# An fp32 modulation with raw tiles as the stationary side, in an eight-core transformer block on Trainium2

## The edit

The 16 early tiles are no longer rounded or split. The raw fp32 tile is the stationary side, and the silu columns, two wide, are the moving side; the sums land as columns in one PSUM entry. A raw buffer is freed by the tile's last product. The row copies and the small column products are gone. Token tiles are loaded behind tiles 1, 4, 7 and 10, and four turned token tiles are made on TensorE behind tile 13.

```diff
     def add_modulation(name, tiles):
         tile[name], entry[name] = len(last), add.entries
-        for i in range(tiles):
-            done = i % GROUP == GROUP - 1 or i == tiles - 1
-            last.append(add.entries if done else None)
-            add.entries += done
+        last.extend([None] * (tiles - 1) + [add.entries])
+        add.entries += 1
...
-FIRST_TOKENS = {2: (0,), 6: (1,), 10: (2,), 13: (3,)}
-FIRST_SQUARES = {2: 0, 6: 1, 10: 2, 13: 3}
+FIRST_TOKENS = {1: (0,), 4: (1,), 7: (2,), 10: (3,)}
+TURNED_EARLY, TURNED_BEHIND = 4, 13
...
         def taken(n):
 
-            return (summed, n - N_W + 1) if n >= N_W else lo_done(n)
+            if n >= N_W:
+                return summed, n - N_W + 1
+            return tile_done(n) if is_direct(n) else lo_done(n)
...
-            def modulation(name, first, last):
-
-                for i in range(first, last):
-                    n, e = TILE[name] + i, ENTRY[name] + i // GROUP
-                    weights(n)
-                    if i % GROUP == 0:
-                        need(pe, freed[e % RING], e // RING)
-                    dst = ps[0:4, e % RING, i % GROUP * P:(i % GROUP + 1) * P]
-                    for k in range(KT):
-                        w_parts = tile(n, k)
-                        mm(dst, cs_pair[:, k, :], w_parts[0], start=k == 0, stop=False)
-                        ins = mm(dst, cs_pair[:, k, :], w_parts[1], start=False, stop=k == KT - 1)
-                    ins.then_inc(full if LAST[n] is not None else m_done, 1)
...
+            def modulation(i):
+
+                n, e = TILE["early"] + i, ENTRY["early"]
+                pe.wait_ge(*loaded(n))
+                for k in range(KT):
+                    ins = mm(ps[:, e % RING, 2 * i:2 * i + 2], raw(n)[:, k, :], cs[:, k, :], start=k == 0, stop=k == KT - 1)
+                ins.then_inc(full if LAST[n] is not None else m_done, 1)
...
-            groups = 2 * KT // GROUP
-            for q in range(groups + 1):
-                if q < groups:
-                    modulation("early", GROUP * q, GROUP * (q + 1))
-                if q:
-                    pe.wait_ge(*drained(ENTRY["early"] + q - 1))
-                    modulation_columns("early_cols", mrow_early, GROUP * (q - 1), GROUP * q)
-
-
-            for t in range(TURN_AHEAD):
+            pe.wait_ge(cond_ready, 1)
+            for i in range(2 * KT):
+                modulation(i)
+                if i == TURNED_BEHIND:
+                    pe.wait_ge(consts, 3)
+                    for t in range(TURNED_EARLY):
+                        turn_input(t)
+
+
+            for t in range(TURNED_EARLY, TURN_AHEAD):
                 turn_input(t)
...
             def hi_split(n):
 
-                if n >= N_W:
+                if n >= N_W or is_direct(n):
                     return
...
-            for n in range(2 * KT):
-                if n < 2 * KT - AHEAD:
-                    hi_split(n + AHEAD)
-                if n in FIRST_SQUARES:
-                    act.wait_ge(first_in[FIRST_SQUARES[n]], 16)
-                    square(FIRST_SQUARES[n])
...
+            for chunk in range(len(first_in)):
+                act.wait_ge(first_in[chunk], 16)
+                square(chunk)
```

More of the change, by code:

```diff
@@ L164, in add_modulation @@
         tile[name], entry[name] = len(last), add.entries
-        for i in range(tiles):
-            done = i % GROUP == GROUP - 1 or i == tiles - 1
-            last.append(add.entries if done else None)
-            add.entries += done
+        last.extend([None] * (tiles - 1) + [add.entries])
+        add.entries += 1
     add.entries = 0
     add_modulation("early", 2 * KT)
-    add("early_cols", tiles=0)
     for j in range(KT):
@@ L275, with is_direct @@
 BUFFER, BEFORE = buffers()
+def is_direct(n):
+    return n < TILE["c", 0]
 def by_pool(n):
+    if is_direct(n):
+        return None
     if n >= TILE["a", 0]:
@@ L290 @@
 LO_COUNT = [sum(q == LO_POOL[n] for q in LO_POOL[:n + 1]) for n in range(N_W)]
+HI_COUNT = [sum(q is not None for q in LO_POOL[:n + 1]) for n in range(N_W)]
 def need(eng, sem, count):
@@ L342, in layer @@
         cs = keep_t("cs", [P, KT, 2])
-        add_pair = keep_t("add_pair", [4, 2])
         sums = keep_t("sums", [P, SLOTS, P])
@@ L371, in layer @@
         h_lo = keep_t("h_lo", [P, KT, HW], F32R)
-        mrow_early, cs_pair = scoped(("mrow_early", [4, 2 * KT * P], F32), ("cs_pair", [P, KT, 4], F32R))
         short = (("z_hi", [P, KT, WIN], F32R), ("z_lo", [P, KT, WIN], F32R), ("c_sb", [P, 2, WCOLS], F32),
@@ L422, in layer @@
             "cond_in par_in rows_in rows_out bc_in xw_in fin_in y_out")
-        first_in = [sem(f"first_in{j}") for j in range(len(FIRST_SQUARES))]
+        first_in = [sem(f"first_in{j}") for j in range(len(FIRST_TOKENS))]
         x_in_done = [None, sem("x_in_done1"), sem("x_in_done2")]
@@ L430, in layer @@
         freed = [sem(f"freed{b}") for b in range(RING)]
-        consts, cond_ready, cond_hi, cond_lo, add_ready, mod_ready = sems(
-            "consts cond_ready cond_hi cond_lo add_ready mod_ready")
+        consts, cond_ready, mod_ready = sems("consts cond_ready mod_ready")
         sumsq, rms, x_scaled, x_turned, x_lo, x_ht, dup_ready = sems(
@@ L550, in weights @@
             def weights(n):
-                pe.wait_ge(hi_ready, n + 1)
+                pe.wait_ge(hi_ready, HI_COUNT[n])
                 pe.wait_ge(*lo_done(n))
@@ L629, in turn_input @@
                 ins.then_inc(x_turned, 1)
-            pe.wait_ge(cond_lo, 1)
-            pe.wait_ge(add_ready, 1)
-            pe.wait_ge(consts, 2)
-            groups = 2 * KT // GROUP
-            for q in range(groups + 1):
-                if q < groups:
-                    modulation("early", GROUP * q, GROUP * (q + 1))
-                if q:
-                    pe.wait_ge(*drained(ENTRY["early"] + q - 1))
-                    modulation_columns("early_cols", mrow_early, GROUP * (q - 1), GROUP * q)
-            for t in range(TURN_AHEAD):
+            pe.wait_ge(cond_ready, 1)
[6 more added lines that the diff above has]
+            for t in range(TURNED_EARLY, TURN_AHEAD):
                 turn_input(t)
@@ L910, in hi_split @@
                     before -= WS
-                if before >= (TILE["a", 0] if n >= TILE["a", 0] else 0):
+                if before >= (TILE["a", 0] if n >= TILE["a", 0] else TILE["c", 0]):
                     act.wait_ge(*tile_done(before))
@@ L1221, in lo_split @@
             def lo_split(n):
-                if n >= N_W or LO_POOL[n]:
+                if n >= N_W or LO_POOL[n] is not False:
                     return
-                dve.wait_ge(hi_ready, n + 1)
+                dve.wait_ge(hi_ready, HI_COUNT[n])
                 vec.tensor_tensor(slots(n)[1], gates_raw(n), slots(n)[0].bitcast(F32),
@@ L1256, in round_tokens @@
                 vec.tensor_tensor(lo, h, hi.bitcast(F32), ALU.subtract).then_inc(x_lo, 1)
[L1258 to L1266, removed]
             scale_tokens(0)
             dve.wait_ge(par_in, 32)
-            e = ENTRY["early_cols"]
+            e = ENTRY["early"]
             dve.wait_ge(full, e + 1)
@@ L1780, in lo_split @@
                     return
-                pool.wait_ge(hi_ready, n + 1)
+                pool.wait_ge(hi_ready, HI_COUNT[n])
                 width = LO_PART if n < TILE["a", 0] else KT
@@ L1807, in _ @@
                                       pattern=[[sign, P]], channel_multiplier=-sign))
[L1808 to L1811, removed]
+            for i in range(len(FIRST_TOKENS)):
+                inverse_root(i)
             lo_split(TILE["c", 0])
```

## The program it belongs to

```python
mod_x = (jax.nn.silu(c) @ ada_w[l] + ada_b[l]).reshape(-1, 6, D_MODEL)[:, :, None, :]
mod_c = (jax.nn.silu(c_ctx) @ ada_w[l] + ada_b[l]).reshape(6, D_MODEL)

hx = _modulate(x, norm1_g[l], mod_x[:, 0], mod_x[:, 1])    # rmsnorm(x) * (1 + scale) + shift
hc = _modulate(ctx, norm1_g[l], mod_c[0], mod_c[1])
px = hx @ w_in[l]
pc = hc @ (w_in[l][:, :CTX_COLS] if last else w_in[l])
...
```

## The kernel as it stood

| | |
|---|---|
| time, median of 3 (lowest to highest) | 780.75 us (778.55 to 783.21) |
| profiled execution: its own time, span of the slowest core | 780.05 us, 778.5 us |
| spans of the 8 cores | 766.6 to 778.5 us |
| TensorE busy | 725.4 us, 93% |
| VectorE, ScalarE, GpSimd busy | 67%, 55%, 46% |
| HBM traffic | 121.94 MB read, 157 GB/s over the span |

### Profiler output for the unedited kernel

How to read it: one execution, slowest core, us unless ns; L and a number is a source line. 1 busy time by engine, 2 the same in 40 slices (tenths; PEclk the granted TensorE clock), 3 DMA queues, 4 the chain that set the end, 5 groups by cost and what they waited for, 6 DMA issues and landing times.

```text
span 778.5 us, 17164 instructions; the slowest of 8 cores (766.6 to 778.5 us)
## 1 busy us (share of the span) xinstructions
PE 725.4 (93%) x5434; PEld 686.7 (88%) x5434; DVE 520.4 (67%) x1044; ACT 424.3 (55%) x905; POOL 358.9 (46%) x359
## 2 busy tenths in 40 slices
PE   3777999999999979999999999999999879999995
PEld 3677999999988869989999989989999868999994
DVE  3467986431367757456764595457778868999996
ACT  4567664443556545645656466546554336666553
POOL 1025346655044424144331355044466567888873
PEclk9779999999999998999999999999999989999998
DMA  8986456555333674452545534352465456888850
GB/s 232 282 282 190 137 163 189 186 194 178 98 110 20 80 160 94 141 140 76 117 144 81 120 108 113 107 138 67 164 230 171 137 206 214 272 261 270 263 186 28
DMA packets 37784, 123.61 MB, mean 159 GB/s; under 512 B 4476, under 2 KB 8752, under 8 KB 37696
## 3 DMA queue, kind: packets, MB, share of 16 engines
q1 hardware_dynamic: 37088, 120.83, 53.4%
q0 software_dynamic: 544, 1.65, 0.5%
q10 hardware_dynamic: 64, 0.03, 0.0%
HBM read 121.94 MB, written 0.56 MB: 157 GB/s over the span
## 4 chain that ended last, share of the span: by engine, by line
PE 48%; DVE 20%; issue 14%; DMA 9%; ACT 5%; POOL 2%; DVEq 1%; SPq 1%; ACTq 0%; POOLq 0%
PE ps L557 13%; PE ps L559 13%; PE ps L558 13%; DMA w_raw<-in_wts 6%; PE ps L732 4%; DVE f_lo L1226 3%; DMA a_bc<-a_rows 2%; DVE cv_a L1704 2%; ACT w_hi L913 2%; DVE cv_b L1704 1%; POOL w_lo L1785 1%; PE ps L743 1%; DVE w_lo L1226 1%; DVE ps L1726 1%; PE ps L744 1%
## 5 line engine op out<-in xcount | busy, mean ns | idle before, releaser
L1785 POOL TENSOR_TENSOR w_lo<-w_raw,w_hi 128x256 fp32r<-128x256 f32 x252 | 218.4, 899 | 280.5 <-ACT w_hi L913 280.5
L557 PE MATMUL ps<-h_hi,w_hi 128*128 128x256 f32 (+2 forms) x640 | 199.5, 312 | 1.9 <-POOL w_lo L1785 1.1
L559 PE MATMUL ps<-h_hi,w_lo 128*128 128x256 f32 (+2 forms) x640 | 195.3, 305 | 0.0
L558 PE MATMUL ps<-h_lo,w_hi 128*128 128x256 f32 (+2 forms) x640 | 195.3, 305 | 0.0
L913 ACT CAST w_hi<-w_raw 128x1024 fp32r<-128x1024 f32 x110 | 114.3, 1046 | 37.9 <-DMA w_raw<-in_wts 23.0
L557 PEld LDWEIGHTS ps<-h_hi,w_hi 128*128 128x128 f32 x640 | 120.9, 189 | 8.5 <-issue 2.8
L559 PEld LDWEIGHTS ps<-h_hi,w_lo 128*128 128x128 f32 x640 | 120.9, 189 | 5.6
L558 PEld LDWEIGHTS ps<-h_lo,w_hi 128*128 128x128 f32 x640 | 120.9, 189 | 5.5
L1226 DVE TENSOR_TENSOR w_lo<-w_raw,w_hi 128x1024 fp32r<-128x1024 f32 x47 | 61.7, 1312 | 38.8 <-ACT w_hi L913 37.9
L920 ACT ACTIVATE w_raw<-w_raw,cs 128x128 f32<-128x128 f32 x256 | 78.4, 392 | 11.2 <-DMA w_raw<-in_wts 11.2
L557 PE MATMUL ps<-w_hi,h_hi 128*128 128x256 f32 x240 | 67.8, 283 | 0.0
(11 more groups left out here) (292 smaller groups left out, 1788.4 us busy)
## 6 DMA issues: line engine op xcount, KB each, us to landing
w_raw<-in_wts SPq DMA_DIRECT2D x179, 512.0 KB, 4.8
f_raw<-in_wts SPq DMA_DIRECT2D x32, 512.0 KB, 5.4
x_in<-in_x SPq DMA_DIRECT2D x4, 512.0 KB, 8.1
x_in<-in_x SPq DMA_DIRECT2D x1, 2048.0 KB, 12.9
m_bc<-m_rows SPq DMA_DIRECT2D x16, 128.0 KB, 8.3
a_bc<-a_rows SPq DMA_DIRECT2D x16, 128.0 KB, 11.0
x_in<-in_ctx SPq DMA_DIRECT2D x1, 1024.0 KB, 8.2
x_win<-in_x POOLq DMA_DIRECT2D x1, 1024.0 KB, 6.8
```

Of the source, the lines that this page charges most:

```text
L557: mm(dst, s_hi, m_hi, start=first, stop=False)
L558: mm(dst, s_hi, m_lo, start=False, stop=False)
L559: return mm(dst, s_lo, m_hi, start=False, stop=last)
L1785: ins = gp.tensor_tensor(slots(n)[1][:, part], gates_raw(n)[:, part], slots(n)[0][:, part].bitcast(F32), ALU.subtract)
```

## A guess before measuring

TensorE at half clock was taken to bound the opening: 7.2 + 16 x 3.57 + 16 early transposes at about 0.22 = 67.8 us, 17.1 later, less about 2 us, net +15: 795 us. Predicted 794 us, range 774 to 799.

## Timing with the edit

New time over old: 1.0238, so slower.

The changed kernel takes 798.51 us (median of 4 runs, 797.64 to 814.7) beside 779.65 us for the kernel before in the same rounds: ratio 1.0238, 95% interval 1.0208 to 1.0267, so 18.9 us slower by the medians. In some runs of this study one or more pairs of cores had a lower mean granted clock than the rest; where an experiment had hardly any other runs, its opening or its undisturbed cores are compared, and not its total.

What follows compares the result with a forecast made beforehand.

Steps and rivals of the forecast that it cites:

- The clock: In the opening, a stream of two-column products on TensorE was expected to run mostly at the 0.50, 1.2 GHz level.
- The tile's price: In the opening, a tile of 16 records on TensorE costs about 3.57 us at half clock, 1.9 at full clock.
- The end of the modulation: In the opening, the last modulation product ends at 67.8 us against 50.67 before, 17.1 us later.
- The early transpositions: Ahead of the first projection product, early transpositions and ready projection weights save about 2 us.
- The net: Over the whole kernel, a loss of 15 us, hardly recovered as only four raw buffers run ahead: 795 us.
- The other side: In the opening, the clock rises about 17 us in, DMA sets pace, 5 to 6 us saved: 775 us; faster 0.37.

## Looking back

### Why the prediction was right

The main cause of the 18.9 us is TensorE's time for the modulation at the half clock. Each of the 16 tiles became 16 records 0.213 us apart, 3.41 us a tile, where its load had taken about 2.2 us. The opening, which had followed the loads, now followed TensorE. With half of those products left out and all else kept, the kernel was back at the time before (ratio 1.0012, interval 0.9973 to 1.0051). With the two sides of the products changed over, the clock rose, and the first projection product came at 52.5 us instead of 69.0. A small part of the loss is another: four turned token tiles made in front of the last two modulation tiles account for 2.3 of the 15.1 us by which the first projection product is late (66.7 us with them put back behind the modulation, 69.0 with them in front).

- **The clock.** The prediction said that a stream of products with two moving columns would run mostly at the 1.2 GHz level, arguing from a stretch of 2 us before in which TensorE was busy throughout with such products at a granted clock of 0.50. It held: four of the eight cores ran the whole modulation there, the other four all but the last two tiles. But that stretch could not have told it apart from the other outcome, and in this the step had luck. In the same trace, on the same core, products with 128 moving columns kept TensorE nearly as busy at the same low clock, and the clock rose only at 37 us (stretch, length, PE busy and records, granted clock, DMA share, GB/s):

```profile
32.00:34.00 2.00, 1.88 (x19) 0.50 0.77 193
```

That neither fp32 nor the raw tiles hold the clock down is shown by the kernel with the sides changed over: 3.57 us for its first tile and 1.91 for each of the rest. That it is no matter of a cold start is shown by 40 transpositions in front: on core 4 the clock was up before 9 us and fell to 0.50 by 16 us, in modulation products with two moving columns and with TensorE never idle. The Trainium skill, in "TensorE: Matmul & The Clock Gate", section "What's actually happening", says that the default state is throttled and activity releases the throttle. The low start agrees: records 0.213 us apart from 7.11 us on. The same section has the clock set by how busy the engine has been recently; read as the busy share of the profile, that would have given the full clock here, and the measurement decides against it: 47.92 us of uninterrupted records did not raise it.
- **The tile's price.** It was taken as 3.57 us at the half clock, from small fp32 products of four rows by 128 columns, and as 1.9 us at the full clock, from fp32 products with one moving column; measured 3.41 and 1.8. The 3.57 us are the busy time of a group of 16 records that stands alone, with the tail of its last record, which is 0.35 us long; tiles that follow each other without a gap do not pay the tail. The Trainium skill, same page, section "LDWEIGHTS (loading the stationary operand)", says that a weight load is paid by its columns, and costs as much with 32 rows as with 128. The trace agrees: a group of 16 records that stands alone took 3.57 us with 4 rows in the kernel before and 3.54 us with 128 rows in the kernel with half of the products, 0.213 us from record to record in both.
- **The end of the modulation.** Forecast 67.8 us, measured 65.2 on the slowest core and about 61.5 to 65.5 on all. The forecast was long by 2.6 us, mostly by 16 times the 0.16 us of the tile.
- **The early transpositions.** This step failed. The prediction said that the early transpositions and the ready projection weights save about 2 us ahead of the first projection product. From the end of the modulation's last product to the start of that product it was 5.5 us before (50.67 to 56.15) and 5.3 after (65.17 to 70.51) on the slowest cores, and 5.3 on the mean of the cores in both, so next to nothing and not 2 us. Behind the modulation the transpositions had run beside the scale, the modulation of the tokens and the splits, so there was nearly nothing to save; in front of it they stand in TensorE's own queue, 3.5 us. With all of them put back behind the modulation, the projections began 2.3 us sooner (66.7 against 69.0), although the early ones are also what the clock rose behind on four cores. The two errors, 2.6 us too long and about 1.9 us too hopeful, nearly cancel, and that the 15 us came out is in part luck.
- **The net.** Forecast 15 us later at the first projection, hardly recovered; measured 15.1 us there and 14.6 at the end of the cores, on the mean of the profiled executions. The time of the slowest core rose by more, 18.9 us between the medians, so that the sum of 795 us and the forecast of 794 fell 4 us short of 798.5, near the upper end of the stated range. In two other executions of the changed kernel the mean of the cores is 2.6 and 4.0 us longer than in the profiled one; where that comes from is not settled, as no trace of them was taken.
- **The other side.** The prediction gave 775 us, 5 to 6 us saved, if the clock rose. Two kernels come near that case: with the sides changed over the clock rose, and with half of the products the modulation took half of its time at the low clock. Both put the opening back under the loads. But the saving was too hopeful: with half of the products the first projection product came at 50.6 us, 3.3 us earlier than before, and the whole kernel was only level with the kernel before.

### What to carry to other kernels

Cost fp32 products with one or two moving columns at the price of the half clock (here 0.213 us a record, two records a product), not at that of the full one, unless a trace shows the clock risen in that very stretch, with that form of product. Where the operands allow either side, try the large one as the moving side and the thin one as the stationary side, and count what it costs to turn the rows that come out. A stretch of 2 us at the low clock is little evidence that its products keep the clock low; look for a longer one, or run them. Taking rounding and subtraction off two engines was worth nothing here where loads set the pace, and the change lost as soon as the third engine needed longer for a tile than its load. Work that would run beside other engines' steps behind a deadline is not free in front of it, in the queue that the deadline waits for.

### What the runs showed of the hardware that was not expected

- The granted clock fell under a TensorE that was busy without a gap: 1.00 up to 14 us and 0.50 from 16 us on (core 4, with 40 transpositions in front), in a stream of fp32 products with two moving columns. Their records are 0.112 us apart at the full clock and 0.213 at the half one.
- One transposition of 128 columns among every two thin records did not raise the clock in 14 tiles (4.3 us each), while behind 16 transpositions in a row, 3.65 us, it rose on four of eight cores, and it rose on all eight after one tile of fp32 products with 128 moving columns, 3.57 us, or early in the second.
- The clock column reads 1.00 from the start of the span to the first recorded change, even where the records are 0.213 us apart and the engine stands at its lower level; there the spacing of records has to be read.
